# Dummy products of the identity on TensorE: 56 instead of 10 ahead of the row transposes, and 32 after the first transposes of x

## The chip, the cores and the metric

One core of one Trainium2 chip runs the whole program. The metric is the device time of one launch in microseconds (us), the median of several runs.

## What is computed

One layer of a hybrid decoder over 512 tokens of width 2048, in float32: a norm, one combined projection, two attention branches that are gated and merged, a second norm, a gated feed-forward part and a final norm. Only its first step lies near the change:

```
h = rms_norm(x, attn_norm_g[layer])
(q_n, kc_n, vc_n, ks_n, vs_n, kw_n, vw_n, g_n,
 q_f, k_f, v_f, f_l, m_a, m_b) = jnp.split(h @ w_in[layer], offsets, axis=-1)
y = xf * lax.rsqrt(jnp.mean(xf * xf, axis=-1, keepdims=True) + EPS)   # in rms_norm
```

## The kernel before

Every engine has a program of its own, written out by hand, and semaphores order them against each other. No planner or scheduler moves anything: on each engine, the instructions run in the order in which the code issues them.

Float32 operands are kept as a high part and a low part, and a product of 128 by 128 by 512 is made as three matmuls (`three`, lines 815 to 817: high by high, high by low, low by high). x is transposed on TensorE in 16 blocks of 128 columns, numbered k = 0 to 15. The norm's scale by token is applied later, on the results, so the products can start before it is known.

The start of the program goes as follows.

- SyncE issues the loads: `ident` (the 128 by 128 identity), the first quarter of x (`x_in`), three small vectors (`rows`), the first weight block (`w_raw`), and then the rest of x and three more weight blocks.
- TensorE waits for `ident` alone and makes 10 products of the identity with itself, in float32, into PSUM bank 7 (line 882). Nobody reads them. Each is recorded as two matmuls. It then waits for `rows` and transposes them (line 886), and transposes x for k = 0, 1, 2 (line 894, four transposes for each k). From there a loop over k transposes x for k + 3, waits for the low part of `hl` for k (`xl_done`) and for a quarter of the first weight block, and makes the three matmuls of the first product for k into bank 0. From k = 8 on it also makes those of the second weight block into bank 1.
- ScalarE, for each k: `hl` (line 1411, the high part of the transposed x, from PSUM), then `m` (line 1412, the same in full), and after k = 0 to 3 and k = 5, 7, 9, 11 the high part of a quarter of a weight block, `w_hi` (line 1397). After the 16 blocks it squares x (line 1420, `sq_junk`, four times), which the norm's scale is made of.
- VectorE, for each k: the low part of `hl` (line 2000) after `m`, and the low part of the same quarter of weights, `w_lo` (line 1971). Later it writes `rs_rep` (line 2016), the norm's scale, which TensorE waits for at line 925 and turns with four float32 products by the identity (line 927).

The transposes of k use bank 4 + k % 4, and wait from k = 4 on until the low part of block k - 4 has been taken out of it. The line numbers are those of the profile.

Of the kernel before, what the change touches and what calls it, by code (L numbers as in the profile page):

```python
# [19 lines left out]
P = 128  # L20
# [163 lines left out]
def slot(c, per=0, i=None):  # L184

    if i is None:
        return Slot(c, c // 2, c % 2)
    return Slot(i * per + c, i * (per // 2) + c // 2, c % 2)
# [22 lines left out]
def build(nc, x, attn_norm_g, w_in, cmp_pos_k, cmp_w1_k, cmp_w2_k, cmp_pos_v, cmp_w1_v, cmp_w2_v,  # L211
# [9 lines left out]
    def at(name, off, shape, dt=F32):  # L221
        return nc.alloc_sbuf_tensor_at(name, shape, dt, offset=BASE + off)
# [143 lines left out]
    ident = at("ident", o, [P, P]); o += 512  # L366
# [16 lines left out]
    pb = [ctx.enter_context(nc.psum_tensor(f"bank{b}", [P, 512], F32)) for b in range(8)]  # L383
# [425 lines left out]
    def _(pe):  # L809
        mm = nc.tensor.matmul  # L810
# [8 lines left out]
        def slot_cols(s, bank, ks=range(KT), wait=True, place=None):  # L819

            hi, lo = place or (w_hi[:, s.par, :], w_lo[:, s.par, :])
            if ks[0] == 0 and wait:
                pe.wait_ge(w_ready, s.n + 3)
            for k in ks:
                w = slice(k * P, k * P + P)
                last = three(pb[bank][:], hi[:, w], lo[:, w], h_hi[:, k, :], h_lo[:, k, :], k == 0, k == KT - 1)
            if ks[-1] == KT - 1:
                last.then_inc(w_used, 1)
            return last
# [47 lines left out]

        bank_a, bank_b, bank_c = (0, 3), 1, (2, 4)

        pe.wait_ge(ident_in, 16)  # L880
        for _ in range(10):
            mm(pb[7][:, 0:P], ident[:], ident[:], start=True, stop=True)

        pe.wait_ge(const_in, 16 * 7)
        for j, (c, n) in enumerate(((0, 120), (120, 88), (208, 64))):
# [3 lines left out]
        def transpose_x(k):  # L889
            pe.wait_ge(x_loaded[k // 4], 16)  # L890
            if k >= 4:
                pe.wait_ge(xl_done, k - 3)
            for t in range(TOK):
                last = nc.tensor.transpose(pb[4 + k % 4][:, t * P:t * P + P], x_in[:, t, k * P:k * P + P], ident[:])
            last.then_inc(xt_ready, 1)

        def wait_part(n, part):
            if part < 3:
                pe.wait_ge(part_ready, n * 3 + part + 1)
            else:  # L900
                pe.wait_ge(w_ready, n + 3)


        for k in range(3):
            transpose_x(k)
        for k in range(KT + 8):
            if k + 3 < KT:
                transpose_x(k + 3)
            if k < KT:
                pe.wait_ge(xl_done, k + 1)  # L910
                wait_part(0, k // 4)
                slot_cols(slot(0), 0, [k], False)
            if k >= 8:
                wait_part(1, (k - 8) // 4)
                slot_cols(slot(1), 1, [k - 8], False)
            if k == 12:

                pe.wait_ge(wg_loaded, 96)
                pe.wait_ge(dve_own, 1)
                pe.wait_ge(cols_ok, 1)  # L920
                mm(pb[3][0:8, 0:512], tabx[:], onehot[:, 0:512], start=True, stop=True)
                mm(pb[2][0:8, 0:P], tabx[:], onehot[:, 512:R_LEN], start=True, stop=True).then_inc(early_ps, 1)
# [130 lines left out]
        for kv in range(2):  # L1053
            for half in range(2):
                last = mm(pb[3][:, kv * 64:kv * 64 + 64], halves[:, kv, half * P:half * P + P], sel[:, half, :],
                          start=half == 0, stop=half == 1)
# [1823 lines left out]
```

## Time and profile before

| | us |
|---|---|
| median of 3 runs | 2670.36 |
| lowest, highest | 2668.97, 2672.11 |
| the profiled execution | 2669.98 |
| its span, first to last instruction | 2668.2 |
| TensorE busy in the span | 2634.6 (99%) |
| mean granted TensorE clock | 0.996 |

Times are counted from the first instruction of the span. The granted clock is a share of full speed: 1.00 stands for 2.4 GHz and 0.50 for 1.2 GHz. A matmul's record overlaps the next one's, so the distance from one start to the next is what a matmul costs in a row, and it is shorter than its recorded length. What ended an engine's idle time stands in brackets behind the instruction that followed it.

### The profile page before, as it was taken

How to read it: one execution, taken by the hardware profiler on the slowest of the kernel's cores; microseconds unless marked ns; L12 is line 12 of the kernel's file. 1: busy time of each engine (PE TensorE's matmuls, PEld its weight loads, DVE VectorE, ACT ScalarE, POOL GpSimd, SP SyncE). 2: the span in 40 equal slices, each digit the busy share in tenths (PEclk: the TensorE clock that was granted, in tenths of full speed). 3: DMA queues.
4: the chain of work that ended last, by engine and by line, in shares of the span. 5: the costliest groups of instructions: out<-in, count | busy, mean ns of one | idle time of the engine just before them, and what ended most of it. 6: DMA issues, size and time to landing. Idle time of an engine off the chain costs nothing.

```text
span 2668.2 us, 39868 instructions
## 1 busy us (share of the span) xinstructions
PE 2634.6 (99%) x14729; PEld 2278.3 (85%) x14729; DVE 2015.4 (76%) x2565; ACT 1228.0 (46%) x1618; POOL 498.0 (19%) x354
## 2 busy tenths in 40 slices
PE   8999999999999999999999999999999999999998
PEld 6899999988888877888889999999999998888886
DVE  5889889875554354542389999999999998888876
ACT  6444444444443244422355555555555544444445
POOL 0144444441443122220001111000000000000002
PEclk9999999999999999999999999999999999999999
DMA  7565665666666589889629888754454446666664
GB/s 222 145 199 176 191 184 177 196 203 188 150 162 185 174 242 254 242 241 253 179 79 223 199 205 197 156 132 116 107 136 110 111 114 233 226 231 221 222 211 151
DMA packets 499163, 489.54 MB, mean 183 GB/s; under 512 B 11589, under 2 KB 376790, under 8 KB 498281
## 3 DMA queue, kind: packets, MB, share of 16 engines
q1 hardware_dynamic: 454855, 367.14, 46.4%
q0 software_dynamic: 36112, 106.36, 16.6%
q10 hardware_dynamic: 8114, 14.95, 1.6%
q8 instruction: 50, 0.82, 0.1%
q14 instruction: 32, 0.26, 0.0%
HBM read 425.46 MB, written 127.96 MB: 207 GB/s over the span
## 4 chain that ended last, share of the span: by engine, by line
PE 93%; DMA 2%; DVE 2%; ACT 2%; issue 1%; SPq 0%; ACTq 0%; DVEq 0%
PE bank L865 23%; PE bank L874 15%; PE bank L1362 14%; PE bank L867 12%; PE bank L815 8%; PE bank L817 8%; PE bank L816 8%; PE bank L1110 2%; PE bank L1104 1%; DMA k_f<-p_dram 1%; DMA w_raw<-in_w_in_dram 1%; DMA d_raw<-in_w_down_dram 1%; DMA w_raw<-in_cmp_w_v_dram 0%; DVE ring_lo L2408 0%; ACT sq_junk L1420 0%
## 5 line engine op out<-in xcount | busy, mean ns | idle before, releaser
L865 PE MATMUL bank<-hl,ring_hi 128*128 128x512 f32 x1032 | 368.4, 398 | 0.5 <-ACT v_sb L1766 0.5
L1362 PE MATMUL bank<-fold_hi,y_slot 128*128 128x512 f32 x1120 | 345.1, 389 | 0.0
L867 PE MATMUL bank<-hl,ring_lo 128*128 128x256 f32 x1032 | 289.8, 281 | 0.0
L1362 PEld LDWEIGHTS bank<-fold_hi,y_slot 128*128 128x128 f32 x1120 | 210.2, 188 | 43.7
L1862 ACT ACTIVATE fold_hi<-x_raw 128x1024 fp32r<-128x1024 f32 x140 | 148.4, 1062 | 201.9 <-PE bank L1362 199.8
L865 PEld LDWEIGHTS bank<-hl,ring_hi 128*128 128x128 f32 x1032 | 194.0, 188 | 46.8 <-ACT v_sb L1766 0.7
L2812 POOL TENSOR_TENSOR v_sb<-v_sb,conv_t 128x512 f32<-128x512 f32 x44 | 67.1, 1526 | 883.3 <-ACT conv_t L1780 869.9
L1742 ACT ACTIVATE ring_hi<-s_a 128x1024 fp32r<-128x1024 f32 x129 | 136.9, 1062 | 203.8 <-PE bank L867 105.3
L1954 DVE TENSOR_TENSOR w_lo<-w_raw,w_hi 128x2048 fp32r<-128x2048 f32 x55 | 125.9, 2288 | 127.9 <-ACT w_hi L1380 127.9
L1362 PE MATMUL bank<-fold_lo,y_slot 128*128 128x512 f32 x560 | 217.8, 389 | 0.0
L865 PE MATMUL bank<-hl,q_ring_hi 128*128 128x512 f32 x600 | 214.3, 399 | 2.3 <-issue 1.9
L867 PEld LDWEIGHTS bank<-hl,ring_lo 128*128 128x128 f32 x1032 | 195.1, 189 | 0.0
L2587 DVE TENSOR_TENSOR fold_lo<-x_raw,fold_hi 128x1024 fp32r<-128x1024 f32 x140 | 172.1, 1230 | 24.3 <-ACT fold_hi L1862 24.3
L815 PE MATMUL bank<-hl,w_hi 128*128 128x512 f32 x448 | 181.1, 404 | 3.6 <-DVE w_lo L1971 3.3
L817 PE MATMUL bank<-hl,w_lo 128*128 128x512 f32 x448 | 175.5, 392 | 0.0
L816 PE MATMUL bank<-hl,w_hi 128*128 128x512 f32 x448 | 175.2, 391 | 0.0
L1380 ACT ACTIVATE w_hi<-w_raw 128x2048 fp32r<-128x2048 f32 x55 | 105.3, 1915 | 142.6 <-PE bank L817 138.5
L867 PE MATMUL bank<-hl,q_ring_lo 128*128 128x256 f32 x600 | 168.5, 281 | 0.0
L2408 DVE TENSOR_TENSOR ring_lo<-raw,ring_hi 128x1024 fp32r<-128x1024 f32 x129 | 164.1, 1273 | 5.8 <-ACT ring_hi L1742 2.5
L2408 DVE TENSOR_TENSOR ring_lo<-s_a,ring_hi 128x1024 fp32r<-128x1024 f32 x129 | 157.5, 1221 | 5.3 <-ACT ring_hi L1742 5.3
L1452 ACT ACTIVATE q_ring_hi<-q_sum 128x1024 fp32r<-128x1024 f32 x75 | 79.6, 1061 | 162.3 <-DVE q_sum L2066 95.0
L1742 ACT ACTIVATE ring_hi<-raw 128x1024 fp32r<-128x1024 f32 x129 | 136.3, 1057 | 25.0 <-PE bank L874 24.2
(393 smaller groups left out, 7041.3 us busy)
## 6 DMA issues: line engine op xcount, KB each, us to landing
raw<-in_w_up_dram SPq DMA_DIRECT2D x43, 1024.0 KB, 7.1
raw<-in_w_up_dram SPq DMA_DIRECT2D x86, 512.0 KB, 7.8
w_s<-in_w_down_dram POOLq DMA_DIRECT2D x30, 1024.0 KB, 12.7
x_raw<-in_w_down_dram SPq DMA_DIRECT2D x30, 1024.0 KB, 5.0
w_raw<-in_w_in_dram SPq DMA_DIRECT2D x26, 1024.0 KB, 7.5
raw<-in_w_in_dram SPq DMA_DIRECT2D x25, 1024.0 KB, 8.6
raw<-in_w_in_dram SPq DMA_DIRECT2D x50, 512.0 KB, 7.3
x_raw<-w_s SPq DMA_DIRECT2D x20, 1024.0 KB, 5.4
```

The lines of the kernel that those rows point to most:

```text
L815: mm(dst, l_hi, r_hi, start=first, stop=False)
L816: mm(dst, l_hi, r_lo, start=False, stop=False)
L817: return mm(dst, l_lo, r_hi, start=False, stop=final)
L865: mm(pb[bank][:], hi[:, w], high_low(y[0][:, k, :], y[1][:, k, :]), start=first and k == 0, stop=False, skip_group_check=True)
L867: last = mm(pb[bank][:, 0:TH], lo[:, w], y[0][:, k, :], start=False, stop=k == KH - 1, skip_group_check=True)
L874: last = mm(pb[bank][:, 0:TH], left[:, w], y[z][:, k, :], start=first and k == 0 and n == 0, stop=k == KH - 1 and n == 2, skip_group_check ...
L1362: last = mm(pb[banks[tt]][:], y[:, z, k, tk], right[:, w], start=first and k == 0 and m == 0, stop=k == 3 and m == 2, skip_group_check=True)
L1742: A(ring_hi[b][:], src, ACT.Copy).then_inc(piece_hi, 1)
L1862: A(fold_hi[k % RING][:], x_raw[b][:, 1024 * h:1024 * h + 1024], ACT.Copy).then_inc(piece_hi, 1)
L1954: V.tensor_tensor(w_lo[:, s.par, :], w_raw[:, s.par, :], w_hi[:, s.par, :].bitcast(F32), ALU.subtract).then_inc(w_ready, 1)
L2408: V.tensor_tensor(ring_lo[b][:], src, ring_hi[b][:].bitcast(F32), ALU.subtract).then_inc(piece_ok, 1)
L2587: V.tensor_tensor(fold_lo[b][:], x_raw[FOLD_AT[p, n] % 4][:, 1024 * h:1024 * h + 1024], fold_hi[b][:].bitcast(F32), ALU.subtract).then_inc ...
```

## The change

The dummy products go into a small function. Ahead of the transposes of `rows` 56 are made in place of 10, still into bank 7 and still with no wait other than the one for `ident`. After the transposes of x for k = 0, 1, 2 and ahead of the loop over k, 32 more are made into bank 0, which the first product of the loop then overwrites. No wait, load or other instruction is added or taken away.

```diff
+        def turn(bank, n):
+            for _ in range(n):
+                mm(pb[bank][:, 0:P], ident[:], ident[:], start=True, stop=True)
+
         pe.wait_ge(ident_in, 16)
-        for _ in range(10):
-            mm(pb[7][:, 0:P], ident[:], ident[:], start=True, stop=True)
+        turn(7, 56)
 
         pe.wait_ge(const_in, 16 * 7)
...
         for k in range(3):
             transpose_x(k)
+        turn(0, 32)
         for k in range(KT + 8):
             if k + 3 < KT:
                 transpose_x(k + 3)
```

On TensorE the head of the program stood as follows before; `rows` and `x_in` are the transposes' inputs, and the first products read `hl` and the weights.

```order
L882 MATMUL bank<-ident 128x128 x10
L886 MATMUL bank<-ident,rows 128x120
L886 MATMUL bank<-ident,rows 128x88
L886 MATMUL bank<-ident,rows 128x64
L894 MATMUL bank<-ident,x_in 128x128 x16
L815 MATMUL bank<-hl,w_hi 128x512
```

Now it is this (line 882 keeps its number, the lines behind it have moved by three).

```order
L882 MATMUL bank<-ident 128x128 x56
L889 MATMUL bank<-ident,rows 128x120
L889 MATMUL bank<-ident,rows 128x88
L889 MATMUL bank<-ident,rows 128x64
L897 MATMUL bank<-ident,x_in 128x128 x12
L882 MATMUL bank<-ident 128x128 x32
L897 MATMUL bank<-ident,x_in 128x128 x4
L815 MATMUL bank<-hl,w_hi 128x512
```

The 16 transposes of the blocks k = 0 to 3 stood in one row; the 32 new products now stand between those of k = 2 and those of k = 3.

## Rows read from the trace of the kernel before

**Rows 1.** Page, parts 1 and 4: busy time of each engine, the chain that ended last
```profile
PE 2634.6 (99%) x14729; PEld 2278.3 (85%) x14729; DVE 2015.4 (76%) x2565; ACT 1228.0 (46%) x1618; POOL 498.0 (19%) x354
...
PE 93%; DMA 2%; DVE 2%; ACT 2%; issue 1%; SPq 0%; ACTq 0%; DVEq 0%
```
**Rows 2.** Windows: us, busy us (records) of PE, PEld, DVE, ACT, POOL, PEclk, DMA share, GB/s
```profile
2.60:7.30 4.70, 4.64 (x20) 4.34 (x20) 0.23 (x1) 1.49 (x2) 3.37 (x4) 1.00 0.94 283
11.30:13.30 2.00, 1.92 (x10) 1.51 (x8) 0.75 (x1) 1.07 (x2) 0.00 (x0) 0.50 1.18 265
13.30:16.50 3.20, 0.00 (x0) 0.00 (x0) 0.69 (x1) 1.45 (x3) 0.00 (x0) 0.50 1.08 358
16.50:21.30 4.80, 4.75 (x15) 3.92 (x16) 3.78 (x6) 4.80 (x10) 0.00 (x0) 0.50 1.12 321
21.30:28.30 7.00, 6.84 (x42) 5.49 (x40) 5.21 (x8) 7.00 (x13) 0.00 (x0) 0.99 1.10 346
```
**Rows 3.** TensorE in order of time: start us, length us, line, records, [idle before]
```profile
2.65 4.64 PE L882 MATMUL bank<-ident 128*128 128x128 f32 x20 [2.65 <-DMA ident<-in_c_ident_dram]
9.79 0.60 PE L886 MATMUL bank<-ident,rows 120*128 120x120 f32 x3 [2.51 <-DMA rows<-in_conv_b_dram]
10.32 2.90 PE L894 MATMUL bank<-ident,x_in 128*128 128x128 f32 x16
16.55 0.77 PE L815 MATMUL bank<-hl,w_hi 128*128 128x512 f32 x1 [3.33 <-DVE w_lo L1971]
...
22.24 0.48 PE L815 MATMUL bank<-hl,w_hi 128*128 128x512 f32 x1
...
23.37 0.48 PE L815 MATMUL bank<-hl,w_hi 128*128 128x512 f32 x1
...
28.37 0.50 PE L815 MATMUL bank<-hl,w_hi 128*128 128x512 f32 x1 [0.23 <-DVE hl L2000]
...
35.35 0.60 PE L894 MATMUL bank<-ident,x_in 128*128 128x128 f32 x4
35.71 0.48 PE L815 MATMUL bank<-hl,w_hi 128*128 128x512 f32 x1
...
48.66 1.13 PE L927 MATMUL bank<-ident,rs_rep 128*128 128x128 f32 x8 [0.40 <-DVE rs_rep L2016]
49.55 0.47 PE L815 MATMUL bank<-hl,wg_hi 128*32 128x512 f32 x1
```
**Rows 4.** Records of lines 882 and 927: ns min/median/max, first and last start
```profile
L882 PE MATMUL bank<-ident x20: 421/421/582, 2.6 to 6.9; 128*128 128x128 f32 x20
...
L927 PE MATMUL bank<-ident,rs_rep x8: 275/275/347, 48.7 to 49.5; 128*128 128x128 f32 x8
```
**Rows 5.** TensorE groups, 10.3 to 11.3, then 11.3 to 13.5 us: busy, mean ns
```profile
L894 PE MATMUL bank<-ident,x_in 128*128 128x128 f32 x8 | 1.2, 292 | 0.0
...
L894 PE MATMUL bank<-ident,x_in 128*128 128x128 f32 x10 | 2.2, 401 | 0.0
```
**Rows 6.** ScalarE in order of time, 11 to 19 us and from 36 us
```profile
11.10 0.69 ACT L1411 ACTIVATE hl<-bank,cols 128x512 fp32r<-128x512 f32 x1 [7.00 <-PE bank L894]
...
15.05 0.63 ACT L1397 ACTIVATE w_hi<-w_raw 128x512 fp32r<-128x512 f32 x1 [2.68 <-DMA w_raw<-in_w_in_dram]
15.59 0.67 ACT L1411 ACTIVATE hl<-bank,cols 128x512 fp32r<-128x512 f32 x1
...
17.24 0.69 ACT L1411 ACTIVATE hl<-bank,cols 128x512 fp32r<-128x512 f32 x1
...
18.90 0.70 ACT L1411 ACTIVATE hl<-bank,cols 128x512 fp32r<-128x512 f32 x1
...
35.99 0.69 ACT L1411 ACTIVATE hl<-bank,cols 128x512 fp32r<-128x512 f32 x1 [0.48 <-PE bank L894]
```
**Rows 7.** VectorE in order of time: one low part of hl, and rs_rep
```profile
27.56 0.75 DVE L2000 SCALAR_TENSOR_TENSOR hl<-bank,cols,hl 128x512 fp32r<-128x512 f32 x1 [0.33 <-ACT m L1412]
...
47.88 0.63 DVE L2016 COPY rs_rep<-st 128x128 f32<-128x128 f32 x4
```

## Prediction

> **What bounds the kernel now.** I read the page first. TensorE is busy for 99% of the span and makes up 93% of the chain that ended last [rows 1], so a microsecond in which its real work starts later is likely to be one at the end, unless another engine holds that place anyway. The change touches nothing but the first 30 us, so those were read in order of time.
>
> TensorE's records there give four things. The 10 dummy products start at 2.65, when the identity has landed, and end at 2.65 + 4.64 = 7.29; the transposes of `rows` start at 9.79, when those vectors have landed, after 2.51 us without work; the transposes of x end at 10.32 + 2.90 = 13.22; and the first product starts at 16.55, after 3.33 us in which TensorE waited for the low part of the weights [rows 3]. The two blocks of dummies lie in these two holes, of 2.5 and 3.3 us.
>
> The granted clock then shows what the holes do. It reads 0.50 (1.2 GHz) from 11.3 to 21.3, and 0.99 from 21.3 on [rows 2]. So some transposes (401 ns in place of 292 [rows 5]) and the first two and a half rounds of products run at half speed. The 1.00 of the window of the first dummies can't be meant [rows 2]: their records last 421 ns, where the same form, a float32 product by the identity, lasts 275 at line 927 [rows 4]. They ran at half speed too, and the clock rose unseen, after the last of them started at 6.9 [rows 4] and before the transposes at 10.32, which ran at 292 ns [rows 5].
>
> Last, who leads in this stretch. ScalarE begins block k = 0 at 11.10, and begins its second piece of work at 15.05, when the first weight block has landed; from there it goes on without a hole until 35.99, where it waits 0.48 us for TensorE [rows 2, 6]. TensorE, slow clock and all, catches up: at 28.37, its product for k = 8, it stands idle for 0.23 us until VectorE's low part of block 8, which started at 27.56 behind ScalarE [rows 3, 7]. **At that point all that the slow clock cost has been made up.** What sets the time is ScalarE's chain from 15.05, and that waits for a load, not for TensorE. The same chain leads on, through the squares of x to `rs_rep` at 47.88, for which TensorE waits 0.40 us again [rows 3, 7].
>
> **The change, step by step.** First, the price of a dummy. Ten are 20 records. At half speed the last start is 4.64 - 0.42 = 4.22 us after the first; take off the 0.16 by which the first record is longer, and 19 steps of 0.214 remain [rows 3, 4], which is 0.43 us for a product. At full speed line 927 does four products from 48.66 to the next start at 49.55, 0.89 us, or 0.2225 each [rows 3].
>
> *The front block* starts at 2.65, as before. Until the clock rises it goes at 0.43, then at 0.2225. If it rises at 6.9, (6.9 - 2.81) / 0.43 = 9.5 products are slow and 46.5 are fast, 10.3 us, and the end is at 17.2. If it rises only at 10.3, 17.4 are slow, 38.6 fast, 8.6 us, and the end is at 18.9. I take the middle, **18.0**. The hole it was to fill ended at 9.79; the block runs 8.2 us past it. Nothing excuses TensorE from that: its instructions run in order, and the transposes stand behind the dummies.
>
> *What is behind it.* From `rows` to x is 10.32 - 9.79 = 0.53 us [rows 3], so x's transposes start at 18.5, and ScalarE's block 0, 0.78 us behind that start (10.32 to 11.10) [rows 3, 6], at 19.3. The weights, landed at 15.05, are now no wait. A round of ScalarE with `hl`, `m` and `w_hi` lasts 17.24 - 15.59 = 1.65 us [rows 6], so without a second block it would reach block 3 at 19.3 + 3 x 1.65 = 24.3, where it was at 18.90 [rows 6]: **5.4 us late** from the front block alone, not 8.2, since the wait for the weights takes up 2.8.
>
> *The second block.* Twelve transposes at full speed, four in 35.71 - 35.35 = 0.36 us [rows 3], take 1.1, so it starts at 19.6. The dummies and the transposes keep TensorE without a hole from 2.65 on, so I take the full clock: 32 x 0.2225 = 7.1 us, to 26.7. The hole of 3.33 us is no longer there, because the load that made it has landed long before. Behind the block stand the transposes of k = 3, and ScalarE gets them 0.64 us after their start (35.35 to 35.99) [rows 3, 6]: block 3 starts at 27.4. **That is 27.4 - 18.9 = 8.5 us late**, so the second block adds 3.1.
>
> *What is made up later.* From block 3 to the low part of block 8, ScalarE and VectorE need 27.56 - 18.90 = 8.7 us [rows 6, 7], and had no hole there to save on. TensorE at full speed needs 23.37 - 22.24 = 1.13 us for a round of four transposes and three matmuls [rows 3], so from 26.7 it has its eight rounds and the transposes of k = 3 done by 26.7 + 0.36 + 8 x 1.13 = 36.1, and then waits for the low part of block 8, which starts at 36.1 and takes 0.75. So the full clock is worth nothing here: TensorE arrives early and waits for ScalarE, which is 8.5 us late. Behind k = 8 both ran at full speed before, and I find nothing that is tied to a fixed time: the later loads are issued on semaphores of the work itself, so they move with it. I carry all 8.5 to the end. With the bounds of the clock's rise it is 7.7 to 9.4.
>
> The sum is made on the profiled execution: 2669.98 + 8.5 = 2678.5. The median before is 0.4 above that execution; I give **2678.7**.
>
> **A rule beside it.** The trace has about 10 us at half clock between 11.3 and 21.3 [rows 2], of which TensorE was at work for 1.92 + 4.75 = 6.7 [rows 2]. The Trainium skill, TensorE: Matmul & The Clock Gate, section Terms, gives the penalty of such time as about the throttled time multiplied by (1 - K/N), which is one half here; as an estimate by that page, 10 us would be worth 5.0, and a time of 2665.4 if the dummies cost nothing. By that rule the change would win. The trace doesn't bear it out for this stretch, since TensorE had caught up with VectorE at 28.37 [rows 3].
>
> **The rivals.**
>
> *Faster: the clock is what counts.* The mechanism is TensorE's lateness between 16.55 and 21.3. If the 6.7 us of work at half clock became 3.3, and that came through, the time would be 2670.4 - 3.3 = 2667.1. It decides only if each block ends before what it covers: the front block by 9.79, the second by 16.55. At 0.2225 us a product, 56 of them need 12.5 us even if all ran fast, from 2.65 to 15.1, so the first condition fails by 5 us; and the wait at 28.37 speaks against the gain itself [rows 3]. Chance 0.06.
>
> *No difference: the delay is swallowed.* The shift is measured from the landing of the first weights at 15.05 [rows 6]. If they land later in the timed runs than in this execution, ScalarE's chain starts later before, not after, and each microsecond takes one off the 8.5; or a later wait for a load that isn't tied to the work hides a part. From 3.2 us on that is within 0.2% of the time before: 2671 to 2675.7. The spread of the runs before, 3.1 us, leaves no room for loads that vary by much from run to run, but they could all lie later than under the profiler. Chance 0.15, of which 0.10 is within 0.2%.
>
> *Slower still: the clock does not do what the dummies are for.* If it stayed at half throughout the front block, 56 x 0.43 = 24.1 us, the block would end at 26.7, 8.7 later than I take, and the time would be 2687.4. Against it speak the 292 ns of the first transposes of x, after only ten dummies and a hole [rows 5]. Chance 0.05.
>
> **How the numbers follow.** The forecast has 0.74: 2678.7, by itself 2676.5 to 2680.5 with the bounds of the clock's rise. The range is 2674.2 to 2681.5: it takes in the half of the second rival that lies near the forecast, and leaves out the first and the third. About 0.2%, 5.3 us, is what a measurement of this kernel tells from no change, so slower means above 2675.7. Slower: 0.74 + 0.05 + 0.05 = 0.84. Within: 0.10. Faster: 0.06.
>
> **What will show it.** In the profile of the changed kernel the front dummies should be 112 records that end near 18, the first ones at 421 ns and the later ones at 275; the second block 64 records of 7.1 us near 19.6 to 26.7. ScalarE's `hl` for k = 0 should start near 19.3, with the wait for the weights gone, and for k = 3 near 27.4, behind a wait for TensorE of some 3 us. The clock should not fall to 0.50 at 11.3, and TensorE should wait at k = 8, near 36.9. Dummies that end by 10, or a product for k = 8 before 34, would prove me wrong, and so would a span that grew by much less than the start of `rs_rep` moved, since then something behind it gave the time back.

## The result and the profile after

| | before | after |
|---|---|---|
| median of 6 runs each, us | 2668.68 | 2678.39 |
| lowest and highest, us | 2667.86, 2672.11 | 2675.59, 2682.43 |
| the profiled execution, us | 2669.98 | 2675.59 |
| its span, us | 2668.2 | 2673.8 |
| TensorE busy in the span, us | 2634.6 | 2648.0 |

The ratio is 1.0037, with a 95% interval from 1.0026 to 1.0047: the changed kernel is 7 to 13 us slower. The forecast was 2678.7 in a range of 2674.2 to 2681.5.

In the changed kernel, line 882 holds both blocks of dummies, and the lines behind it are three or four further on. TensorE in order of time (start us, length us, line, records, idle before it in brackets; compare [rows 3]):

```profile
2.66 14.40 PE L882 MATMUL bank<-ident 128*128 128x128 f32 x112 [2.66 <-DMA ident<-in_c_ident_dram]
16.89 0.55 PE L889 MATMUL bank<-ident,rows 120*128 120x120 f32 x3
17.38 1.53 PE L897 MATMUL bank<-ident,x_in 128*128 128x128 f32 x12
18.74 7.31 PE L882 MATMUL bank<-ident 128*128 128x128 f32 x64
25.89 0.60 PE L897 MATMUL bank<-ident,x_in 128*128 128x128 f32 x4
26.25 0.48 PE L815 MATMUL bank<-hl,w_hi 128*128 128x512 f32 x1
...
35.98 0.50 PE L815 MATMUL bank<-hl,w_hi 128*128 128x512 f32 x1 [0.29 <-DVE hl L2004]
```

The front block ends at 17.06, and the transposes of `rows` follow it with no wait, where they came at 9.79 before. The second block takes 7.15 us from one start to the next. The product for k = 8 starts at 35.98 instead of 28.37, 7.6 us later, and again TensorE stands idle before it until VectorE delivers.

ScalarE in order of time (compare [rows 6]):

```profile
18.16 0.69 ACT L1415 ACTIVATE hl<-bank,cols 128x512 fp32r<-128x512 f32 x1 [14.05 <-PE bank L897]
...
19.31 0.63 ACT L1401 ACTIVATE w_hi<-w_raw 128x512 fp32r<-128x512 f32 x1
...
26.53 0.69 ACT L1415 ACTIVATE hl<-bank,cols 128x512 fp32r<-128x512 f32 x1 [3.23 <-PE bank L897]
...
43.60 0.69 ACT L1415 ACTIVATE hl<-bank,cols 128x512 fp32r<-128x512 f32 x1 [0.48 <-PE bank L897]
```

The wait for the first weights, 2.68 us before, is gone. In its place stand a longer first wait for the transposes (14.05 in place of 7.00) and a new one of 3.23 us for those of block 3, behind the second block of dummies. The wait of 0.48 near the end of the stage is the same as before.

Stretches of the changed kernel's start (window, its length, busy us and records of PE, PEld, DVE, ACT, POOL, granted clock, DMA share, GB/s; compare [rows 2]):

```profile
2.66:5.90 3.24, 3.24 (x15) 3.24 (x16) 0.21 (x1) 1.43 (x2) 3.24 (x4) 1.00 0.95 321
5.90:17.00 11.10, 11.10 (x100) 11.10 (x100) 0.00 (x0) 0.00 (x0) 0.09 (x1) 1.00 1.13 266
17.00:18.70 1.70, 1.70 (x16) 1.50 (x15) 0.44 (x1) 0.54 (x1) 0.00 (x0) 1.00 1.17 297
18.70:25.90 7.20, 7.20 (x67) 7.20 (x66) 4.05 (x6) 4.59 (x9) 0.00 (x0) 1.00 0.92 318
```

The records say when the clock rose: 15 of them in the first 3.24 us, 0.22 us apart, and 100 in the next 11.10, 0.111 apart; by their single starts the pace changes at 6.1. The granted clock reads 1.00 in both windows. From the rise on the start stays at full speed, and the fall that had come by 11.3 before does not come.

Of the 7.6 us at the product for k = 8, all 7.6 are left at the products by `rs_rep` (48.66 before, 56.28 after) and 5.6 at the end of the span. What waited for whom on TensorE shows where the 2.0 went (us in total, times, longest; `issue` stands where the profile shows nothing that was waited for), first before, then after:

```profile
PE bank L815 <- DVE w_lo L1960: 4.2, 2, 3.2
...
PE bank L865 <- issue: 1.9, 1, 1.9
PE bank L1104 <- ACT pt_f L1684: 1.6, 2, 1.3
```

```profile
PE bank L815 <- DVE w_lo L1964: 3.5, 2, 2.1
...
PE bank L865 <- issue: 1.5, 1, 1.5
...
PE bank L1108 <- ACT pt_f L1688: 0.5, 1, 0.5
```

Three waits far behind the change (near 88 and 618 us, and between 950 and 1070) were shorter by 0.4, 0.7 and 1.1 us. Whether that is a delay made up was asked of the next runs.

### The profile page after: what moved, and what is told of

It reads as the page before. It is cut to its first block, busy times and chain, and to the rows that moved or that the text cites. A ratio compares the mean times of both kernels' runs of the same rounds, so it can differ in the third digit from the quotient of the medians.

```text
span 2673.8 us, 40180 instructions
## 1 busy us (share of the span) xinstructions
PE 2648.0 (99%) x14885; PEld 2292.7 (86%) x14885; DVE 2016.9 (75%) x2565; ACT 1229.7 (46%) x1618; POOL 499.6 (19%) x354
## 4 chain that ended last, share of the span: by engine, by line
PE 94%; DVE 2%; DMA 2%; ACT 2%; issue 1%; POOL 0%; SPq 0%; ACTq 0%; DVEq 0%; POOLq 0%
PE bank L865 23%; PE bank L874 15%; PE bank L1366 14%; PE bank L867 12%; PE bank L815 8%; PE bank L817 8%; PE bank L816 8%; PE bank L1114 2%; PE bank L1108 1%; PE bank L882 1%; DMA d_raw<-in_w_down_dram 1%; DMA w_raw<-in_cmp_w_v_dram 0%; DMA k_f<-p_dram 0%; DVE ring_lo L2412 0%; ACT sq_junk L1424 0%
```

## The experiments

Two theories stood against each other. Mine: what the dummies cost is the delay of the transposes that ScalarE's chain begins with, and the slow clock that they remove had cost nothing. The rival: the clock counts, and only the length of the blocks hides what it gives. Beside them, two simple prices: each dummy product costs its 0.2225 us at the end, or later stages give the delay back.

Each edit is to the changed kernel unless it says otherwise. "Product k = 8" and "by `rs_rep`" are start times in the run's trace, "to before" is the median less the median of the kernel before on the same chip.

| run | front + second | product k = 8 | by `rs_rep` | median us | to before |
|---|---|---|---|---|---|
| before | 10 + 0 | 28.37 | 48.66 | | |
| e0 changed again | 56 + 32 | 36.27 | 56.57 | 2677.54 | +9.1 |
| e1 front only | 56 + 0 | 33.30 | 53.60 | 2674.91 | +6.5 |
| e2 second only | 10 + 32 | 30.43 | 50.72 | 2670.37 | +1.9 |
| e3 blocks that fit | 22 + 14 | 27.75 | 48.01 | 2669.94 | +1.5 |
| e4 no dummies | 0 + 0 | 28.29 | 48.57 | 2669.40 | +0.8 |
| e5 front doubled | 112 + 32 | 49.04 | 69.33 | 2690.09 | +21.5 |
| e6 ScalarE's order | 10 + 0 | 28.12 | 48.39 | 2669.86 | +1.3 |
| e7 that order, fitted | 22 + 18 | 28.00 | 48.24 | 2668.55 | -0.1 |
| e8 and order of loads, fitted | 22 + 18 | 26.57 | 46.87 | 2667.66 | -0.9 |
| e9 the same, slow clock | 10 + 0 | 27.54 | 47.82 | 2668.36 | -0.2 |

The intervals of the ratios are 0.1 to 0.15% to either side, 2 to 4 us. Differences under that are read from the traces, not from the medians.

**The changed kernel again (e0), no edit.**

> The changed kernel once more, to see how far its time and its clock vary. My theory (the dummies push back the transposes of x by a fixed amount, and nothing gives it back): product for k = 8 between 35.5 and 37.2 us, 7 to 9 later than before, and a median 7 to 10 us above the kernel before. The spread of its runs then comes from the moment at which the clock rises in the front block (0.43 us or 0.2225 us a product): 17.0 to 18.9 us for the end of the block. Rival (the loss varies because a later wait gives back a different part): the end of the front block within 0.3 us of 17.06 again, and the shift of the span still more than 1 us away from the shift of the product for k = 8.

The ratio was 1.0040 (1.0027 to 1.0054). The front block ended at 17.35, so 7.9 us were lost at k = 8 and 5.2 at the end of the span. The same waits as above were again shorter than in the profile of before, `w_lo` at 3.2 and the one on `issue` at 1.4. But what lies behind does not follow the delay. From `rs_rep` to the end of the span it is 2619.5 us before, 2617.5 and 2616.8 in the two profiles of the changed kernel, 2619.7 in e5, which has the largest delay of all, and 2616.9 to 2620.2 in the runs below that lose nothing (e3, e4, e6 to e9). Nor is all of it chance: in these traces, the wait on `issue` is much the same where the number of dummies is, 1.7 to 1.9 with 10 (before, e6, e9), 0.5 to 0.9 with 36 to 56 (e1, e2, e3, e7, e8), and 1.4 and 1.5 with 88; and the waits on `pt_f` are 1.6 to 1.9 in total with at most 10 dummies and at most 1.2 with more. No run shows why.

The rival's condition, an end of the block within 0.3 of 17.06, is met by a hair, and neither side is shown by this run.

**Each block alone (e1, e2).**

```diff
-        turn(0, 32)          # e1
...
-        turn(7, 56)          # e2
+        turn(7, 10)
```

> The front block of 56 alone, without the 32. My theory: ScalarE's chain starts when the front block lets the transposes through, at 18.2 to 19.3 us, and the wait for the first weights swallows some 2.7 us; block 3 of hl at 23.1 to 24.3, the product for k = 8 at 32.5 to 33.8, and the time 4.2 to 5.4 above the kernel before. Rival (each dummy product passes to the end at its own price): the front block costs 46 x 0.2225 = 10.2. Rival (the gain of the full clock counts): 1 to 2.

> 10 dummies in front as before, and the 32 after the first transposes of x. My theory: the second block starts at 11.4 and lies mostly in the hole before the first product at 16.55 and before ScalarE needs block 3 at 18.9. At full speed it ends at 18.5 and the time stays within 1 us of the kernel before; if the clock still falls at 11.3 as before and comes back some 5 us later, it ends near 21 and costs about 3. Rival (each dummy passes to the end): 7.1. Rival (the full clock at the first products is worth something): 2 to 3 us faster.

The front block alone cost 4.9 us at k = 8 and a ratio of 1.0023 (1.0013 to 1.0033), 3.5 to 8.8 us; its median, 6.5 above, lies over the 4.2 to 5.4 that I had expected, which the interval takes in. The second alone cost 2.1 at k = 8 and 1.0008 (0.9999 to 1.0018). Neither the 10.2 and 7.1 of "each dummy passes to the end" nor a gain of 2 to 3 us is there. The traces show the swallowed parts. Alone, the front block's delay takes up ScalarE's wait for the weights. Alone, the second block starts at 11.69 and lies first in the hole, up to about 16.4, and then beside ScalarE's first blocks; only ScalarE's wait for block 3 is left, 2.08 us (ScalarE in order of time, second block only):

```profile
14.93 0.63 ACT L1401 ACTIVATE w_hi<-w_raw 128x512 fp32r<-128x512 f32 x1 [2.68 <-DMA w_raw<-in_w_in_dram]
...
20.98 0.69 ACT L1415 ACTIVATE hl<-bank,cols 128x512 fp32r<-128x512 f32 x1 [2.08 <-PE bank L897]
```

From its start to that of the transposes behind it, the second block took 20.34 - 11.69 = 8.65 us there, not 7.15, since the clock had fallen just ahead of it and came back in it (windows, second block only):

```profile
9.60:11.60 2.00, 1.93 (x15) 1.73 (x16) 0.44 (x1) 0.62 (x2) 0.00 (x0) 0.96 0.97 135
11.60:14.60 3.00, 3.00 (x16) 3.00 (x15) 0.75 (x1) 0.65 (x2) 0.00 (x0) 0.50 1.14 324
14.60:20.40 5.80, 5.80 (x53) 5.80 (x52) 3.39 (x5) 3.98 (x7) 0.00 (x0) 0.98 1.13 327
```

**The clock by itself (e3, e4).** Blocks that fit into the holes, and no dummies at all.

```diff
-        turn(7, 56)
+        turn(7, 22)          # e3; in e4 both calls are left out
...
-        turn(0, 32)
+        turn(0, 14)
```

> 22 dummies in front and 14 after the first transposes of x: sized to the two holes (end near 9.8 and near 14.6), so that the clock is kept and nothing is pushed back. My theory: the first rounds of products run at full speed, but the product for k = 8 still starts at 28.4 plus or minus 0.5, with TensorE idle before it, since ScalarE's chain from the landing of the first weights sets it; time within 1 us of the kernel before. Rival (the slow clock cost something, and only the length of the blocks hid it): product for k = 8 at 25 to 26, time 2 to 3.3 us below the kernel before.

> No dummy product at all, neither the 10 nor the 32. TensorE then works at half speed from the transposes of rows at 9.8 us until some microseconds into the first products. My theory: still free of cost, since ScalarE's chain starts with the landing of the first weights near 15 us and TensorE catches up by k = 8: product for k = 8 at 28.4 plus or minus 0.6 (shifted only as that landing is), time within 1.5 us of the kernel before. Rival (the clock counts): TensorE reaches k = 8 later than VectorE's low part, at 29.5 or more, and the time is 1.5 to 4 us above the kernel before.

Both stayed with the kernel before: 1.0004 (0.9995 to 1.0013) and 1.0005 (0.9996 to 1.0014). With the fitted blocks all of TensorE's work ran at full speed from 7.8 us on, and the product for k = 8 came at 27.75, 0.6 earlier and just outside what I had expected; but the first weights had landed 0.78 earlier in that run (14.27 in place of 15.05). The front block was a little long (`rows` at 10.15 in place of 9.79), which the wait for the weights took up. One more thing was not as I had expected: TensorE did not wait for ScalarE before k = 8, but three blocks earlier for x (TensorE in order of time, fitted blocks; the transposes of block 8 stand ahead of the products of blocks 5 to 7):

```profile
23.96 0.66 PE L897 MATMUL bank<-ident,x_in 128*128 128x128 f32 x4 [1.09 <-DMA x_in<-in_x_dram]
...
27.40 0.60 PE L897 MATMUL bank<-ident,x_in 128*128 128x128 f32 x4
27.75 0.47 PE L815 MATMUL bank<-hl,w_hi 128*128 128x512 f32 x1
```

So the third quarter of x is a second floor, close under ScalarE's. Without any dummy, nearly all transposes up to block 5 and the second product ran at half speed. The first product did not, against what I had expected: its record lasts 0.47 us, where it lasts 0.77 with the ten dummies of the kernel before. The product for k = 8 came at 28.29 behind VectorE, as before (TensorE, no dummies):

```profile
16.48 0.47 PE L815 MATMUL bank<-hl,w_hi 128*128 128x512 f32 x1 [2.33 <-DVE w_lo L1973]
...
18.53 0.78 PE L815 MATMUL bank<-hl,w_hi 128*128 128x512 f32 x1
...
28.29 0.50 PE L815 MATMUL bank<-hl,w_hi 128*128 128x512 f32 x1 [0.25 <-DVE hl L2002]
```

The rival on the faster side falls with these two: full speed throughout gains nothing that can be told apart, and neither do the first ten dummies.

**The price of one more dummy (e5).**

```diff
-        turn(7, 56)
+        turn(7, 112)
```

> The changed kernel with 112 instead of 56 products in front. My theory: each further product costs its full 0.2225 us at the end, 56 x 0.2225 = 12.5 us on top of the changed kernel, so 20 to 22 above the kernel before, with the product for k = 8 12.5 later than in the changed kernel (about 48.5). Rival (later stages give back a part of a larger delay): below 10 us on top.

The product for k = 8 came 12.77 later than in e0:

```profile
49.04 0.50 PE L815 MATMUL bank<-hl,w_hi 128*128 128x512 f32 x1 [0.28 <-DVE hl L2004]
```

Against the kernel before, each on its own chip, the median rose by 21.5 - 9.1 = 12.4, and the count says 12.5. So a delay that is all beyond the holes passes to the end. The rival "later stages give it back" falls: against the profile of the kernel before, the product for k = 8 came 20.7 later, and the span is 20.8 longer.

**When the clock does count (e6 to e9).** If ScalarE and the loads are what hides the clock, taking them out of the way should bring it out. In e6 (from the kernel before) and e7, ScalarE and VectorE take the first three blocks of x ahead of the first weights; e7 has dummies that fit, the second block of them just before the first product.

```diff
-            if k < 4:
-                hi_parts(slot(0), [k])
-            elif k in (5, 7, 9, 11):
+            if 2 <= k < 6:
+                hi_parts(slot(0), [k - 2])
+            if k in (5, 7, 9, 11):
                 hi_parts(slot(1), [(k - 5) // 2])
```

> The kernel before with its 10 dummies, but ScalarE and VectorE take blocks 0 to 2 of x before the first quarter of the weights, and the quarters after blocks 2, 3, 4 and 5 instead of 0, 1, 2 and 3. ScalarE no longer stands idle for 2.7 us until the weights land, so its chain is some 2.3 us ahead. My theory: now TensorE is the one that is late, since it runs at half speed from 16.5 to 21.3, and its product for k = 8 can start at 28.1 at the earliest: gain 0 to 0.4 us at that product. Rival (TensorE's clock is without effect whatever ScalarE does): product for k = 8 about 1.8 to 2.3 us earlier, near 26.3.

> The same order on ScalarE and VectorE, with 22 dummies in front and 18 more after the transposes of block 3, just before the first product, so that TensorE runs at full speed and nothing waits for the dummies. My theory: here the full clock counts, because ScalarE has been taken out of the way: product for k = 8 at 26.3 to 27, 1.4 to 2 us earlier than before, the next limit being the landing of the third quarter of x near 23.9; time 1 to 2 us below the kernel before, which is close to what can be told apart. Rival (the clock is without effect): the same as the run with the order alone.

The order alone did what was expected of it, 28.12, with no idle time of TensorE before k = 8 and ScalarE waiting for TensorE instead (1.85 us for block 4). The product for k = 8 (TensorE, e6):

```profile
28.12 0.50 PE L815 MATMUL bank<-hl,w_hi 128*128 128x512 f32 x1
```

With the clock at full speed I had expected 26.3 to 27, and measured 28.00. The cause is the floor of e3 (TensorE, e7):

```profile
24.20 0.66 PE L897 MATMUL bank<-ident,x_in 128*128 128x128 f32 x4 [1.97 <-DMA x_in<-in_x_dram]
```

I had counted the load for block 8, but not that three rounds of products stand behind its transposes. In e8 and e9 the third quarter of x is loaded ahead of the second weight block, whose quarters are taken two blocks later; e8 has the fitted dummies of e7, e9 the 10 of the kernel before.

```diff
-            if c < 2:
-                load_block(slot(c), START_BLOCKS[c])
+            if c in (0, 2):
+                load_block(slot(c // 2), START_BLOCKS[c // 2])
...
-            if k in (5, 7, 9, 11):
-                hi_parts(slot(1), [(k - 5) // 2])
+            if k in (7, 9, 11, 13):
+                hi_parts(slot(1), [(k - 7) // 2])
```

> The run with the new order on ScalarE and the fitted dummies missed because the third quarter of x landed at 24.2 us: the transposes of block 8 waited for it, and the products of blocks 5 to 7 stood behind them. Here the third quarter of x is loaded ahead of the second weight block, and ScalarE and VectorE take that block's quarters after blocks 7, 9, 11 and 13. My theory: ScalarE and the loads are both out of the way, and TensorE runs at full speed: product for k = 8 at 26.2 to 27.0, 1.4 to 2.2 us earlier than before, with the start of the products by rs_rep earlier by as much. Rival (something else holds that product, whatever the clock): 27.8 to 28.4 again.

> The same order of loads and of ScalarE, but with the 10 dummies of the kernel before, so that TensorE is at half speed in its first rounds of products. My theory: TensorE is the one that is late: product for k = 8 at 28.0 to 28.4 with no idle time before it, and the difference to the run with the fitted dummies, 1.2 to 2 us at that product, is what the full clock is worth once nothing else is in the way. Rival (the clock has no effect): the product at the same time as in that run.

The product for k = 8, e8 and then e9:

```profile
26.57 0.50 PE L815 MATMUL bank<-hl,w_hi 128*128 128x512 f32 x1 [0.29 <-DVE hl L2005]
```

```profile
27.54 0.49 PE L815 MATMUL bank<-hl,w_hi 128*128 128x512 f32 x1
```

At full speed TensorE waits, at half speed it is waited for, and the difference is 0.97 us, still 0.95 by `rs_rep` (46.87 and 47.82). That is the worth of the clock here once the rest is out of the way, read from one trace of each; I had said 1.2 to 2, and e9 was 0.5 better than expected. By `rs_rep`, e8 is 1.8 us ahead of the kernel before, the best of all. In the medians that is 0.9, at a ratio of 1.0000 (0.9991 to 1.0009): not to be told from no change.

## Why the prediction was right, and where it was off

**What bounds the start.** Right. ScalarE's chain from the landing of the first weights sets k = 8 in the kernel before: e4 takes all dummies away and e3 keeps the clock up, and both reach k = 8 within 0.7 us of it (28.29 and 27.75 against 28.37). But the margin is small: with ScalarE out of the way, TensorE at the slow clock comes to k = 8 at 28.12 (e6), only 0.25 sooner. A floor that I had not seen lies right beside these two, the third quarter of x at 24 us (e3, e7).

**The price of a dummy.** Right: 0.43 and 0.2225 us a product were forecast. The second block gives 7.15 / 32 = 0.223 at full speed, and e5 12.77 / 56 = 0.228, which holds the different moments of the clock's rise in e0 and e5 as well.

**The front block.** The mechanism was right and the moment of the clock's rise was off. I took the bounds 6.9 and 10.3 from the profile of before, as if they belonged to the program. In the changed kernel's profile the clock rose at 6.1. In e0, e1 and e3 the front dummies were slow until about 6.8, 7.4 and 7.8, by the starts of their records. The end was 17.06, 17.35 and 17.73 where I had 18.0, and ScalarE's block 3 came at 26.53 where I had 27.4. That is the 0.9 us by which 8.5 was too much at k = 8.

**The split between the blocks.** 5.4 and 3.1 were forecast; e1 shows 4.9 for the front, at an end of 17.73, and e0 less e1, set to the same end, 36.27 - 33.30 + 0.38 = 3.35 for the second. Alone the second costs 2.1 (e2), since the hole then swallows most of it; two delays that cover the same wait don't add up from their single prices.

**The rest.** "I carry all 8.5 to the end" held by the medians (9.7 and 9.1, intervals 7 to 13 and 7 to 14) and by e5. In the single profiles 2.0 and 2.7 us went lost on the way, which the prediction had named as a sign of being wrong. It is not a delay made up, since in e5 nothing is lost. In part it may go with the number of dummies, as the waits near 88 us and between 950 and 1070 do (e0); the prediction had put such a term at nothing, and its cause is open. That the profiles differ by 5.6 and the medians by 9.7 comes from which executions were traced: that of the changed kernel is the fastest of its six, 2.8 below their median, and that of the kernel before lies 1.3 above its own (5.6 + 2.8 + 1.3 = 9.7). Whether the medians, 9.7 and 9.1, really lie above the 7.6 and 7.9 of the traces stays open: the intervals take these in, and a later rise of the clock in other runs could add up to 1.8 us (18.9 less 17.06), but no trace here shows one as late as that.

**The number.** That 2678.7 lies 0.3 from the median is in part luck. The kernel before came out at 2668.68 in six runs, 1.7 below the 2670.36 that I started from, and the change cost 9.7 where the forecast is 8.3 above that start; the two nearly cancel. Two figures of the prediction don't follow from its sum: the median of before and 8.5 make 2678.9, and 7.7 to 9.4 on the profiled execution make 2677.7 to 2679.4, where it has 2676.5 to 2680.5.

**The rule and the clock.** The half clock of the kernel before lasted some 10 us [rows 2], and removing it changed nothing that can be told apart (e3, ratio 1.0004, 0.9995 to 1.0013); in e9 it lasted about as long, and removing it gave 0.95 us (e8). The Trainium skill, TensorE: Matmul & The Clock Gate, section Terms, prices such time at about half of it, 5.0 us as an estimate by that page. The runs agree with it only as an upper bound: here, time at the slow clock cost what the engine was late at the next point where it was waited for.

## What to carry to other kernels

Price a filler by its own form and its own clock before sizing it: a float32 product of the identity was two records and 0.2225 us at full speed, 0.43 before the clock rose, and 56 of them outlast a hole of 2.5 us by far. On an engine that runs in order, filler is free up to the end of the wait it covers, and from there every product is paid in full. And before warming an engine, look for the first point after the slow stretch where it stands idle: if there is one, the stretch was already made up.

## What the runs showed of the hardware

- **The granted clock reads 1.00 until its first recorded change, whatever the clock is.** In e6 it reads 1.00 for the whole start, while the first products lasted 0.63 to 0.78 us and later ones 0.39 to 0.48 (TensorE, e6):

```profile
17.34 0.63 PE L817 MATMUL bank<-hl,w_lo 128*128 128x512 f32 x1
...
23.00 0.39 PE L817 MATMUL bank<-hl,w_lo 128*128 128x512 f32 x1
```

```profile
16.30:21.40 5.10, 5.05 (x16) 4.19 (x17) 2.59 (x4) 2.90 (x6) 0.00 (x0) 1.00 1.14 325
```

  At the start of a trace, the durations tell the clock and the row doesn't.
- **The clock can fall while TensorE is at work.** In e2 it fell at 11.4, 1.8 us after TensorE had taken up work again at 9.67 behind a hole of 2.3, and came back at 14.8; TensorE was at work all that time (the windows above, whose 0.96 and 0.98 give the two moments).
- **The moment of the first rise is not the program's.** The front dummies, started within 0.1 us of each other, were slow until about 6.1, 6.8, 7.4 and 7.8 us in four profiles (after, e0, e1 and e3).
